# RMS norms with tokens on partitions, and a new order of work around each norm, in a one-core two-block kernel

### What does this kernel compute?

```python
def rms_norm(x, g):
    y = x * rsqrt(mean(x * x, axis=-1, keepdims=True) + 1e-6)
    return y * g
def swiglu(h, w1, w3, w2):
    return (silu(h @ w1) * (h @ w3)) @ w2
def first_block(x, ...):
    x = x + 0.5 * swiglu(rms_norm(x, ffn1_norm), ...)          # norm na
    p = rms_norm(x, mix_norm) @ w_in                           # norm nb
    y_a = rwkv7_mixer(...) @ rwkv_proj                         # chunked delta rule
    y_b = fox_mixer(...) @ fox_proj                            # attention with forget gates
    x = x + (gate_a * y_a + gate_b * y_b) @ w_out
    x = x + 0.5 * swiglu(rms_norm(x, ffn2_norm), ...)          # norm nc
    return rms_norm(x, final_norm)                             # norm nd
def second_block(x, c, ctx, c_ctx, w_ada, ...):
    mod_x = silu(c) @ w_ada + b_ada;  mod_c = silu(c_ctx) @ w_ada + b_ada
    x   = x   + 0.5 * g1x * swiglu_2(modulate(rmsnorm(x, norm_ffn1), sh1x, sc1x), ...)    # norm ne
    ctx = ctx + 0.5 * g1c * swiglu_2(modulate(rmsnorm(ctx, norm_ffn1), sh1c, sc1c), ...)  # norm nf
    # retention and Fourier mixer: x takes norm ng, ctx takes norm nh
    x = x + g2x * y_x
    x = x + 0.5 * g3x * swiglu_2(modulate(rmsnorm(x, norm_ffn2), sh3x, sc3x), ...)        # norm ni
    return rmsnorm(x, norm_final)                                                         # norm nj
```

### What does the change do?

The sum of squares is made with tokens on the partitions: each tile of squares is the stationary operand, 128 tokens at a time, and a narrow moving operand of ones and zeros puts the sums of the two token halves into two columns of 128 partitions. Root and reciprocal work on 128 x 2. `norm_spread` brings the result back to all partitions along the free axis, by a product of its broadcast column with the identity, into PSUM, where the scaling reads it. For nd and ne both sums are made of the same squares, with 4 columns (`SQW` holds ones and the squared gain of the first block's final norm, `nf` in the parameters), and the norm ne is worked out from them. The first unit behind a norm runs the two passes that need only `H_HI` for all tiles and then the third; the very first unit runs its three passes one after another. The `W_LO` of the unit behind a feed-forward moves behind the last additions. The last product of the feed-forward with context makes the 8 main tiles first and the 8 context tiles after them, in tiles of 256 columns instead of 512. The sums are strewn between other products where the squares come late (`within`), or run together (dense); `keep_clock` issues products whose result nobody reads. Some `ada` products move. The output goes out in four pieces by SyncE's queue instead of two by GpSimd's.

```diff
-ADA_INV = 26
-
-ADA_AFTER = {PHASE["fox_qk"] - 1: 3, PHASE["fox_v"] + 1: ADA_INV}
+ADA_INV = 27
+
+ADA_AFTER = {PHASE["fox_qk"] - 1: 2, PHASE["fox_v"] + 1: ADA_INV}
...
-        NORM_BANK = {n: BK8[b][:, 0:ROWS] for n, b in (("na", 4), ("nb", 3), ("nf", 5), ("nc", 2), ("nd", 4), ("ne", 5),
-                                                       ("ng", 3), ("nh", 2), ("ni", 2), ("nj", 3))}
+        NORM_BANK = dict(na=4, nb=3, nf=5, nc=2, nd=3, ng=3, nh=2, ni=2, nj=3)
+
+        def sums(name):
+
+            return BK8[NORM_BANK[name]][:, ROWS:ROWS + (4 if name == "nd" else 2)]
+
+        def spread_of(name):
+
+            return BK8[5][:, 0:512] if name == "nd" else BK8[NORM_BANK[name]][:, 0:ROWS]
...
-        def split_lo(dve, s, j=None, j0=0):
...
-            nc.vector.tensor_tensor(W_LO[s % RING][:], RAW[u % RING][:], W_HI[s % RING][:].bitcast(F32),
-                                    ALU.subtract).then_inc(lo_done, 1)
+            o = slice(0, UNIT) if part is None else slice(part * UNIT // 2, (part + 1) * UNIT // 2)
+            last = nc.vector.tensor_tensor(W_LO[s % RING][:, o], RAW[u % RING][:, o], W_HI[s % RING][:, o].bitcast(F32), ALU.subtract)
+            if part != 0:
+                last.then_inc(lo_done, 1)
+
+        def two(acc, w_hi, w_lo, x_hi, first):
+
+            nc.tensor.matmul(acc, w_hi, x_hi, start=first, stop=False)
+            nc.tensor.matmul(acc, w_lo, x_hi, start=False, stop=False)
 
         def three(acc, w_hi, w_lo, x_hi, x_lo, first, last):
 
-            nc.tensor.matmul(acc, w_hi, x_hi, start=first, stop=False)
-            nc.tensor.matmul(acc, w_hi, x_lo, start=False, stop=False)
-            return nc.tensor.matmul(acc, w_lo, x_hi, start=False, stop=last)
+            two(acc, w_hi, w_lo, x_hi, first)
+            return nc.tensor.matmul(acc, w_hi, x_lo, start=False, stop=last)
...
+            for k in range(0, KT, 2):
+                sp.wait_ge(S("final"), k + 2)
+                sp.dma_start(out[:, k:k + 2], NT[:, k:k + 2]).then_inc(S("stored"), 16)
+            sp.wait_ge(S("stored"), 64)
...
-            def norm_sum(name, k, tmp=NT):
+            def norm_sum(name, k, tmp=NT, first=0, last_k=7):
...
-                last = nc.tensor.matmul(NORM_BANK[name], con("ones"), tmp[:, k], start=(k == 0), stop=(k == 7))
-                if k == 7:
+                w = 4 if name == "nd" else 2
+                for tt in range(2):
+                    last = nc.tensor.matmul(sums(name), tmp[:, k, tt * P:(tt + 1) * P], SQW[:, k, 2 - 2 * tt:6 - 2 * tt] if w == 4 else
+                                            ONE3[:, 1 - tt:3 - tt], start=(k == first and tt == 0), stop=(k == last_k and tt == 1))
+                if k == last_k:
                     last.then_inc(S("norm_ssq"), 1)
 
             def norm(name, tmp=NT):
                 for k in range(KT):
                     norm_sum(name, k, tmp)
+
+            def keep_clock(n, bank):
+
+                for _ in range(n):
+                    nc.tensor.matmul(BK8[bank][:, 0:ROWS], con("ident"), CON[:, 0:ROWS], start=True, stop=True)
...
+            def norm_spread(name):
+
+                pe.wait_ge(S("norm_rec"), NORM[name] + 1)
+                for q in ((2, 3, 0, 1) if name == "nd" else (0, 1)):
+                    last = nc.tensor.matmul(spread_of(name)[:, q * P:(q + 1) * P], RSTD[:, q:q + 1].to_broadcast([P, P]), con("ident"),
+                                            start=True, stop=True)
+                last.then_inc(S("norm_spread"), 1)
 
...
+                            if t == 0 and k % 2:
+                                norm_sum("nd", 4 * w + k // 2)
...
+                    if t == 0 and f == 0:
+                        for k in range(KT):
+                            pe.wait_ge(S("norm_hi"), KT * NORM_H[h_name] + k + 1)
+                            for w in range(2):
+                                c = (w * KT + k) * P
+                                nc.tensor.matmul(tile(w), W_HI[sl][:, c:c + P], H_HI[:, 0, k], start=(k == 0), stop=False)
+                        wait_unit(s, j, j0)
+                        for w in range(2):
+                            for k in range(KT):
+                                c = (w * KT + k) * P
+                                nc.tensor.matmul(tile(w), W_LO[sl][:, c:c + P], H_HI[:, 0, k], start=False, stop=False)
+                    elif t == 0:
+                        for k in range(KT):
...
+                            pe.wait_ge(S("norm_hi"), KT * NORM_H[h_name] + k + 1)
+                            for w in range(2):
+                                c = (w * KT + k) * P
+                                two(tile(w), W_HI[sl][:, c:c + P], W_LO[sl][:, c:c + P], H_HI[:, 0, k], k == 0)
+                    if t == 0:
+                        for k in range(KT):
                             pe.wait_ge(S("norm_h"), KT * NORM_H[h_name] + k + 1)
-                        c = (w * KT + k) * P
-                        if apart:
-                            last = three(BK8[2 * t + w][:, 0:ROWS], W_HI[sl][:, c:c + P], W_LO[sl][:, c:c + P],
-                                         H_HI[:, 0, k], H_LO[:, 0, k], k == 0, k == KT - 1)
-                        else:
-                            last = three(BK8[2 * (t % 2) + w][:, 0:n], W_HI[sl][:, c:c + P], W_LO[sl][:, c:c + P],
-                                         rh(k), rl(k), k == 0, k == KT - 1)
-                        if k == KT - 1:
...
-                    if i == 10:
+                    if i == 10 and then != "nd":
...
+                    for q, t in ([(q, 0) for q in range(4)] + [(q, 1) for q in range(4)] +
+                                 [(q, t) for q in range(4, 16) for t in range(2)]):
...
+                        last.then_inc(psum_ready if h else S("main_down"), 1)
+                        if q == 9:
+                            norm(then)
+                        if q == 11:
+                            norm_spread(then)
...
                     up_ctx(0)
-                    norm(h_name)
-                    up_ctx(1)
+                    up_ctx(1, (0,))
+                    norm_spread("nd")
+                    up_ctx(1, (1,))
...
+            pe.wait_ge(S("warm_in"), 1)
+            for _ in range(7):
+                nc.tensor.matmul(BK8[0][:, 0:ROWS], WARM[:, 0:P], WARM[:, P:P + ROWS], start=True, stop=True)
+            pe.wait_ge(S("one3"), 1)
+            for k in (6, 7, 0):
+                norm_sum("na", k, first=6, last_k=0)
             pe.wait_ge(S("con_in"), 16)
-            norm("na")
+            keep_clock(1, 0)
+            norm_spread("na")
+            keep_clock(2, 0)
             ffn(0, "ffn1", 1, "na", "nb")
 
-            ada(12)
+            ada(4)
+            norm_spread("nb")
+            ada(4)
             xh, xl = (lambda k: H_HI[:, 0, k]), (lambda k: H_LO[:, 0, k])
-            cols("fox_qk", [4, 5, 6], xh, xl, ROWS, "fqk_out", first=("norm_h", KT * NORM_H["nb"]))
+            cols("fox_qk", [4, 5, 6], xh, xl, ROWS, "fqk_out", first=("norm_hi", "norm_h", KT * NORM_H["nb"]))
 
...
-            ada(8)
+            ada(12)
...
-                 behind={3: lambda: norm("nc")})
+                 within={(7, 4): lambda: norm_sum("nc", 0), (7, 6): lambda: norm_sum("nc", 6)})
+            keep_clock(2, 0)
+            norm_sum("nc", 7)
+            keep_clock(1, 0)
+            norm_spread("nc")
+            keep_clock(2, 0)
...
+            cols("ret_q", [0, 1, 4, 5, 6, 7, 4, 5], xh, xl, ROWS, "rq_out", first=("norm_hi", "norm_h", KT * NORM_H["ng"]),
+                 behind={1: lambda: norm("nh", NT3), 2: lambda: norm_spread("nh")}, free=ret_q_free)
...
-                A(STD[:], NORM_BANK[name], ACT.Sqrt, scale=1.0 / DM, bias=par("epsr")).then_inc(S("norm_std"), 1)
+                A(STD[:, 0:2], sums(name).rearrange("p (t w) -> p t w", t=2)[:, :, 0], ACT.Sqrt, scale=1.0 / DM, bias=par("epsr")).then_inc(S("norm_std"), 1)
...
-            for k in range(KT):
-                square("ne", 0, k, "nd_x", k + 1)
-            root("ne")
+            act.wait_ge(S("ne_ssq"), 1)
+            A(STD[:, 2:4], STD[:, 2:4], ACT.Sqrt, scale=1.0 / DM, bias=par("epsr")).then_inc(S("ne_std"), 1)
...
-            def scale(name, half, k, gain, dst, sem="norm_t"):
-                V.scalar_tensor_tensor(out=dst[:, k], in0=XC[:, half, k], scalar=gain(k), in1=RSTD[:],
+            def scale(name, half, k, gain, dst, sem="norm_t", cols_=None):
+                V.scalar_tensor_tensor(out=dst[:, k], in0=XC[:, half, k], scalar=gain(k), in1=(spread_of(name) if cols_ is None else cols_),
...
-                link(V.reciprocal(RSTD[:], STD[:]))
+                V.reciprocal(RSTD[:, 0:2], STD[:, 0:2]).then_inc(S("norm_rec"), 1)
...
-            def norm_rows(name, half, gain, shift=None, tmp=NT):
-                for k in range(KT + 2):
-                    if k < KT:
-                        scale(name, half, k, gain, tmp)
-                    if k >= 2:
```

(164 more changed lines are left out.)

67 lines of the change are left out of this document (47 added, 20 removed).

### Where does the old version spend its time?

How to read it: one execution, slowest core, us unless ns; L and a number is a source line. 1 busy time by engine, 2 the same in 40 slices (tenths; PEclk the granted TensorE clock), 3 DMA queues, 4 the chain that set the end, 5 groups by cost and what they waited for, 6 DMA issues and landing times.

```text
span 1781.4 us, 32228 instructions
## 1 busy us (share of the span) xinstructions
PE 1719.9 (97%) x13366; PEld 1563.4 (88%) x13366; DVE 1059.6 (59%) x1570; ACT 652.5 (37%) x763; POOL 5.2 (0%) x13
## 2 busy tenths in 40 slices
PE   6999999899998999999999999899999999999997
PEld 6999898677998999998888888888889799989997
DVE  6676748442567667766445455952357634777766
ACT  4333455222445333442222122523256334443332
POOL 0000000000000000000000000000000000000000
PEclk9999999999899999999999999999999999999999
DMA  6545556676144555522223223232223334535551
GB/s 244 188 183 185 195 192 237 235 263 240 68 170 157 180 188 184 186 79 94 102 86 116 96 77 112 80 134 95 97 75 106 116 140 171 187 144 188 187 187 48
DMA packets 37537, 267.74 MB, mean 150 GB/s; under 512 B 4192, under 2 KB 4448, under 8 KB 5456
## 3 DMA queue, kind: packets, MB, share of 16 engines
q1 hardware_dynamic: 36432, 262.37, 40.6%
q0 software_dynamic: 1024, 4.17, 0.6%
HBM read 265.48 MB, written 1.05 MB: 150 GB/s over the span
## 4 chain that ended last, share of the span: by engine, by line
PE 92%; DVE 4%; ACT 2%; issue 2%; DMA 1%; SPq 0%; DVEq 0%; POOL 0%; ACTq 0%
PE PS L329 24%; PE PS L330 24%; PE PS L331 24%; PE PS L542 2%; PE PS L544 2%; PE PS L543 2%; PE PS L562 2%; PE PS L979 2%; PE PS L407 1%; PE PS L1012 1%; PE PS L999 1%; ACT W_HI L316 1%; PE PS L783 1%; DVE RSTD L1465 1%; PE PS L966 1%
## 5 line engine op out<-in xcount | busy, mean ns | idle before, releaser
L329 PE MATMUL PS<-H_HI,W_HI 128*128 128x256 f32 (+1 forms) x2128 | 653.1, 307 | 21.0 <-DVE H_LO L1457 11.9
L330 PE MATMUL PS<-H_LO,W_HI 128*128 128x256 f32 (+1 forms) x2128 | 648.3, 305 | 0.0
L331 PE MATMUL PS<-H_HI,W_LO 128*128 128x256 f32 (+1 forms) x2128 | 647.9, 304 | 0.0
L316 ACT ACTIVATE W_HI<-RAW 128x2048 fp32r<-128x2048 f32 x213 | 407.3, 1913 | 589.7 <-PE PS L331 558.6
L324 DVE TENSOR_TENSOR W_LO<-RAW,W_HI 128x2048 fp32r<-128x2048 f32 x213 | 487.3, 2288 | 187.0 <-ACT W_HI L316 186.4
L329 PEld LDWEIGHTS PS<-H_HI,W_HI 128*128 128x128 f32 x2128 | 411.2, 193 | 41.4 <-issue 25.1
L330 PEld LDWEIGHTS PS<-H_LO,W_HI 128*128 128x128 f32 x2128 | 411.4, 193 | 15.3 <-issue 0.2
L331 PEld LDWEIGHTS PS<-H_HI,W_LO 128*128 128x128 f32 x2128 | 411.2, 193 | 15.0
L329 PE MATMUL PS<-HID_HI,W_HI 128*128 128x256 f32 (+1 forms) x704 | 218.4, 310 | 3.3 <-DVE XC L1507 3.3
L330 PE MATMUL PS<-HID_LO,W_HI 128*128 128x256 f32 (+1 forms) x704 | 217.9, 310 | 0.0
L331 PE MATMUL PS<-HID_HI,W_LO 128*128 128x256 f32 (+1 forms) x704 | 217.9, 309 | 0.0
(11 more groups left out here) (315 smaller groups left out, 1739.8 us busy)
## 6 DMA issues: line engine op xcount, KB each, us to landing
RAW<-stream SPq DMA_DIRECT2D x249, 1024.0 KB, 4.8
XC<-xin SPq DMA_DIRECT2D x2, 512.0 KB, 4.6
XC<-xin POOLq DMA_DIRECT2D x1, 1024.0 KB, 6.4
out<-NT POOLq DMA_DIRECT2D x2, 512.0 KB, 2.9
CON<-consts POOLq DMA_DIRECT2D x1, 548.0 KB, 6.0
LW<-lora POOLq DMA_DIRECT2D x1, 512.0 KB, 6.6
DFT<-dft POOLq DMA_DIRECT2D x1, 512.0 KB, 3.8
ROPE<-rope POOLq DMA_DIRECT2D x1, 256.0 KB, 3.5
```

What stands on the lines that cost most here:

```text
L316: nc.scalar.activation(W_HI[s % RING][:], RAW[u % RING][:], ACT.Copy).then_inc(hi_done, 1)
L329: nc.tensor.matmul(acc, w_hi, x_hi, start=first, stop=False)
L330: nc.tensor.matmul(acc, w_hi, x_lo, start=False, stop=False)
L331: return nc.tensor.matmul(acc, w_lo, x_hi, start=False, stop=last)
```

### What were the times without the change?

| what | value |
|---|---|
| median of 3 runs | 1783.11 us |
| the profiled execution | 1783.19 us |
| its span | 1781.4 us |
| PE busy | 1719.9 us (97%) |
| DVE busy | 1059.6 us (59%) |
| ACT busy | 652.5 us (37%) |
| mean granted TensorE clock | 0.988 of full speed |
| bytes moved | 267.74 MB, 150 GB/s on average |
| chain that ended last | PE 92%, DVE 4%, ACT 2%, issue 2%, DMA 1% |

### What did the forecast say?

TensorE was taken to bound the kernel, busy 97% of the span, its remaining time lost at the norms. Gains norm by norm summed to 28.5 us, a little lost again, giving 1756 us, between 1747 and 1768 us.

### Did it help?

The changed kernel takes 1774.12 us (median of 6 runs, 1772.45 to 1779.24), against 1782.34 us for the kernel before (median of 6 runs). The profiled execution took 1774.31 us, its span is 1772.5 us, which is 8.9 us less than the span before, and its mean granted clock is 0.986.

What follows compares the result with a forecast made beforehand.

Steps and rivals of the forecast that it cites:

- small products and new waits: On TensorE's path: a little of the 28.5 us gained is lost again to small products and waits of the new order.
- The norm at the end of the first block (nd, with ne): At nd/ne: 5 us saved, 1.7 us from additions no longer delayed, and the 3.46 us sum becoming two more columns.
- The norms behind the two output products (nc, ni): At nc and ni: 3 us saved each, including a part of 1.3 us of clock.
- Fewer sums stand in front: At the norms: fewer sums ahead of the first product, which waits for H_HI, not H_LO; no separate size.
- strongest way to the other side: Small f32 products and spread cost what they replace, third pass late, idle PE's clock drops: about 1789 us; slower 0.02.
- late third pass: At each norm: VectorE's regrouped scale and rest start the third pass late; part of the case giving about 1789 us.
- The clock was counted as a gain: At nc and ni: part of 16 x 0.08 = 1.3 us comes back, from a clock of 0.92 behind nc.
- The stretch of the recurrences and norm nf: At nf and nh: 1 us saved together, hidden for the most part.
- the start: At the start: 4.5 us saved of the 6.4 us wait and the sums.
- the norm behind the first feed-forward: At nb: 3.5 us saved, as W_LO no longer delays additions (1.7 us), and by shorter chain and sums.
- the end with smaller stores: At the end: 3 us saved by sum, root, reciprocal and smaller stores.
- The main tiles ahead of the context tiles: At ng: 5.5 us saved; its 4.2 us wait goes behind the context tiles, against about 1 us for narrower products.

### Why was the prediction wrong?

It named the right direction and mechanism, TensorE's idle time at the norms, and was wrong by 18.1 us in the size: 1756 us forecast, 1774.1 measured. The single gains were forecast to sum to 28.5 us, with 1.4 us taken off for small products and new waits together; 8 to 9 us came.

**The main cause of the outcome.** The short chain through root and reciprocal and the first passes that need only the high parts did their work: the waits of 20.2 us for the first low parts behind a norm are gone. But two pieces of the new order of work gave much of it back, a weight preparation that stalls TensorE at one norm and sums strewn into the products ahead of two others. Put right together, they bring the kernel from 1774.1 to 1762.2 us (ratio to before 0.9877, interval 0.9861 to 0.9894), 11.9 of the 18.1 us that were missing:

- *The norm at the end of the first block (nd, with ne), forecast at 5 us saved, cost 2.6.* The 1.4 us taken off for small products and new waits anywhere was too little for this place alone. The low part of the second context unit's weights (2.21 us on VectorE) had been put behind the norm's reciprocal, which waits for sums strewn into the first context unit. TensorE stood still for 3.2 us, while VectorE had been idle for most of the 14 us ahead of that, and then ran behind it at half clock (1.2 of 2.4 GHz) for 6.8 us from 761.2 us on. With those low parts made before the reciprocal the kernel took 1764.7 us; the stretch at nd was 5.9 us shorter. With the stall left and filled with dummy products it took 1771.0 us and the stretch was 2.5 us shorter: the clock is 2.5 us of the loss, the wait itself 3.4. In two more traces with the same stall the norm cost 1.4 and 2.2 us, so the clock's part is 1.3 to 2.5 us. The Trainium skill, in "TensorE: Matmul & The Clock Gate", section "What's actually happening", says that the throttled state is the default and activity releases it. By that rule the fillers should hold the clock, and the trace agrees: 1.00 over 14.4 us with them, 0.79 over 13.2 us without.
- *The norms behind the two output products (nc, ni), forecast at 3 us each, gave 1.1 and 0.1.* Their sums were strewn into the last tiles of the product. The prediction counted them as sums that no longer stand in front of the norm. All but the last didn't stand there before either: they ran while VectorE and ScalarE finished the last tile. From the last addition to the end of the first rounding it takes 3.77 us with strewn and with dense sums. Strewn, they stop the product for 0.9 us, for squares that aren't added yet, and then take their own time in it. With the sums dense again the kernel took 1765.8 us, and both norms gave 3.2 us, close to the forecast; at ni 1.0 us of the difference is a clock dip in the changed kernel's trace alone, so dense sums are worth about 2.1 us at each.

**"Fewer sums stand in front" did not hold.** The separate sum of ne (3.46 us) was to become two more columns, and the sums at other norms were to get cheaper. An instruction with 2 columns still takes about 0.12 us, where one of 256 columns took 0.22 (in a row of 16) to 0.26 (in a row of 6), and twice as many are needed because each covers 128 tokens: 12 narrow ones take 1.40 to 1.50 us, 6 wide ones took 1.56. At nd the eight strewn sums add 0.44 us each, 3.5 us, and the spread 0.9 to 1.0 us, where the two sums took 1.56 and 3.46 us before. So some 0.6 us were saved there and not 3.5, which fits that the norm gave only 3.3 of the forecast 5 us with the stall gone. Over the whole kernel, with each instruction counted from where the one before it ended, sums and spreads take 22.1 us against 19.2 for the sums before. The prediction named this as part of its strongest way to the other side, together with a late third pass; the late pass did not come, as no wait for a low part of the rows is left. With each narrow product issued twice, the kernel took 1800.4 us; an instruction took 0.114 us in a stretch at full clock, so 128 more of them make about 14.6 of the 26 us that it was slower; the rest is put down to the clock, whose mean was 0.970 to 0.981, and was not tried apart. In "TensorE: Matmul & The Clock Gate", section "LDWEIGHTS (loading the stationary operand)", the Trainium skill has a load take about its columns divided by 1.2 in ns, by which 128 columns are 107 ns (an estimate from that page); the measured 0.114 us lies close to it. No run here changed the columns of the stationary operand alone, so that the load sets the price of these is argued, not shown.

**The clock was counted as a gain at nc and ni only.** The prediction had up to 1.3 us come back at each. It came back at nc (0.92 before, 1.00 after), and the fillers are the reason: without them it was 0.61 over 13 us there and the kernel took 1778.7 us. It did not foresee the dips that the change itself makes, at nd and in one trace at ni (0.59 from 1566.0 to 1570.2).

**The stretch of the recurrences and norm nf** was to give about 1 us with nh, and lost 2.5 in the trace. This is not settled as an effect of the change. From 454 to 471 us the granted clock is 0.50 in the changed kernel's trace, 0.71 to 0.90 in traces of four kernels that are the same up to there:

```profile
454.00:471.00 17.00, 16.64 (x93) 16.00 (x93) 5.22 (x10) 7.58 (x12) 0.00 (x0) 0.50 0.00 0
```

In those four the stretch moved by -2.1 to +0.3 us against the kernel before. What starts these dips and what ends them was not tried.

**What was about right:** the start (4.0 us of 4.5), the norm behind the first feed-forward with its earlier additions (2.6 of 3.5), the end with smaller stores (2.4 of 3). The main tiles ahead of the context tiles gave 3.8 of 5.5 us; there the waits of 4.2 and 0.6 us did go, 0.9 us for two spreads and 0.6 us of a new wait for the hidden rows came instead, and a sum stayed about as dear as it had been (1.24 us against 1.33).

### What carries over to other kernels?

When an operation is moved behind another in an engine's order, ask what that one waits for: here 2.2 us of weight preparation behind a reciprocal of 0.18 us became a stall of 3.2 us and 3.4 to 6.8 us at half clock. A sum that runs while the other engines finish the last tile cost nothing here, and strewing it into the product made the product wait. Count small products on TensorE by the instruction, here about 0.11 us each with 2 or 4 columns, and put fillers into gaps that can't be closed. Idle time that is filled with products nobody reads is not time gained: of 23.7 us of idle time that went, 8.9 us came off the span.

### What did the runs show of the hardware that was not expected?

A filler of 256 f32 columns that nobody reads is worth its place: thirteen of them save 4.6 us (1778.7 against 1774.1 us; 3.8 us if each is taken against the kernel before in its own comparison), although they are 9.6 us of busy time.

Dense narrow products next to a gap may hold the clock less well than wide ones; this is not shown. With 24 of them in a row at the norm behind the first feed-forward the granted clock was 0.56 over 7.5 us. With 12 at the same place it stayed at 1.00 in the changed kernel's trace, and fell to half for 3.4 us in two others whose code is the same up to there. Strewn between wide products, 8 at a time, they left it at 1.00. No run put wide products in a row in that place with the same gap ahead of them.

The time of a run goes with its clock. The six runs of the changed kernel have 0.984 to 0.988 at 1772.5 to 1775.2 us, and 0.982 at 1779.2; an effect of under 3 us is better read from the stretch that it acts on than from two medians.
